# Mixture of experts on one core: the up of expert e+1 placed ahead of the down of expert e, with its weight loads reordered

### Which function is being tuned?

```python
def moe_ffn(h, router_w, router_b, w_gate_up, b_gate_up, w_down, b_down):
    logits = (h @ router_w).astype(jnp.float32) + router_b.astype(jnp.float32)
    top_logit, top_idx = lax.top_k(logits, TOP_K)
    gate = jax.nn.softmax(top_logit, axis=-1)
    ...
    def expert_block(args):
        xe, e = args
        gu = xe @ w_gate_up[e] + b_gate_up[e]
        gt, up = jnp.split(gu, 2, axis=-1)
        gt = jnp.minimum(gt, SWIGLU_LIMIT)
        up = jnp.clip(up, -SWIGLU_LIMIT, SWIGLU_LIMIT)
        act = (up + 1.0) * (gt * jax.nn.sigmoid(SWIGLU_ALPHA * gt))
        return act @ w_down[e] + b_down[e]
    ...
    return jnp.einsum('nk,nkd->nd', gate.astype(y.dtype), y)
```

### Which lines change?

On TensorE the up of e+1 now runs ahead of the down of e. The late blocks are split: `late_up` of e follows the down of e-1, and `late_down` of e follows the down of e; blocks past the first run in a loop of their own after all experts. SyncE follows with `refill_up(e + 1)`, which loads the up weights of e+3, and then `refill_down(e)`, which loads the down weights of e+1. The six matmuls that added the down bias ahead of the experts are gone: the turned gates and the bias are placed in `gT` and `ysb`, and the first combine adds them. The gates are worked out after routing, and VectorE and ScalarE loops follow the new order. The store of the delta state is issued by ScalarE instead of GpSimd, and the last part of that state is written later. Only new lines are shown where an old loop gave way to another.

```diff
         gates = take(NT, E + 1)
-        flags = take(E * LATER).bitcast(I32)
+        flags = take(E * LATER + 1).bitcast(I32)
+        late_g = take(N)
         bias_at = at[0]
...
@@ -412,36 +415,70 @@
             blocks = sp.alloc_register("sp_blocks")
             sp.reg_mov(blocks, 0)
 
-            def refill(e, p, up_too=True):
+            downs = sp.alloc_register("sp_downs")
+            sp.reg_mov(downs, 0)
+
+            def refill_up(e, p):
 
                 later = sp.value_load(flags[0:1, bass.ds(e * LATER, 1)], min_val=0, max_val=1)
                 with sp.If(later):
                     sp.reg_add(blocks, blocks, 1)
+                    sp.wait_ge(sem("late_h_mm"), sp.snap(blocks))
+                    sp.sem_inc(sem("late_released"), 1)
+                for r in range(KD // 2):
+                    sp.wait_ge(sem("h_mm"), KD // 2 * e + (r + 1))
+                    load_gu(e + 2, p, (r,))
+
+            def refill_down(e):
+
+                later = sp.value_load(flags[0:1, bass.ds(e * LATER, 1)], min_val=0, max_val=1)
+                sp.wait_ge(sem("y_mm"), e + 1)
+                sp.sem_inc(sem("late_released"), 1)
+                with sp.If(later):
+                    sp.reg_add(downs, downs, 1)
+                    sp.wait_ge(sem("late_y_mm"), sp.snap(downs))
+                    sp.sem_inc(sem("late_released"), 1)
+                load_dn(e + 1)
+
+            refill_up(0, 0)
+            with expert_loop(sp, 0, E // 2 - 2) as i:
+                for p in range(2):
+                    refill_up(2 * i + p + 1, 1 - p)
+                    refill_down(2 * i + p)
+            refill_up(E - 3, 1)
+            for e in range(E - 4, E - 1):
+                refill_down(e)
+            later = sp.value_load(flags[0:1, bass.ds((E - 2) * LATER, 1)], min_val=0, max_val=1)
+            with sp.If(later):
+                sp.reg_add(blocks, blocks, 1)
+                sp.sem_inc(sem("late_released"), 1)
+            sp.wait_ge(sem("h_mm"), KD // 2 * (E - 1))
+            with sp.If(later):
+                sp.wait_ge(sem("late_h_mm"), sp.snap(blocks))
+                sp.sem_inc(sem("late_released"), 1)
+            sp.dma_start(fg, final_g.rearrange("(o n) -> o n", o=1).to_broadcast([P, D])).then_inc(sem("ld_fg"), 16)
+            later = sp.value_load(flags[0:1, bass.ds((E - 1) * LATER, 1)], min_val=0, max_val=1)
+            with sp.If(later):
+                sp.reg_add(blocks, blocks, 1)
+                sp.sem_inc(sem("late_released"), 1)
+
+
...
-                    if up_too:
-                        sp.wait_ge(sem("late_h_mm"), sp.snap(blocks))
-                        sp.sem_inc(sem("late_released"), 1)
-                if up_too:
-                    for r in range(KD // 2):
-                        sp.wait_ge(sem("h_mm"), KD // 2 * e + (r + 1))
-                        load_gu(e + 2, p, (r,))
-                sp.wait_ge(sem("y_mm"), e + 1)
-                sp.sem_inc(sem("late_released"), 1)
-                with sp.If(later):
-                    sp.wait_ge(sem("late_y_mm"), sp.snap(blocks))
-                    sp.sem_inc(sem("late_released"), 1)
-                load_dn(e + 1)
-
-            with expert_loop(sp, 0, E // 2 - 1) as i:
-                for p in range(2):
-                    refill(2 * i + p, p)
-            refill(E - 2, 0, up_too=False)
-            sp.dma_start(fg, final_g.rearrange("(o n) -> o n", o=1).to_broadcast([P, D])).then_inc(sem("ld_fg"), 16)
+                                sp.sem_inc(sem("late_released"), 1)
             for i, t in enumerate(LAST_ORDER):
                 sp.wait_ge(sem("y_out"), i + 1)
                 out = y_prompt[t * P:(t + 1) * P] if t < 2 else y_sample
...
@@ -518,9 +557,6 @@
                 pool.tensor_tensor(zf, zf, hp[t][:, 0], ALU.subtract).then_inc(sem("parts"), 1)
                 pool.wait_ge(sem("cast"), 2 * t + 2)
                 pool.tensor_tensor(hp[t][:, 2], zf, hp[t][:, 1], ALU.subtract).then_inc(sem("parts"), 1)
-                if t == 0:
-                    pool.wait_ge(sem("s_s_done"), H)
-                    pool.dma_start(delta_s.rearrange("s h k v -> k (s h) v"), s0).then_inc(sem("s_s_out"), 16)
             pool.wait_ge(sem("cast"), 2 * NT - 1)
             pool.tensor_tensor(z2, z2, za[P - NS:P], ALU.subtract).then_inc(sem("parts"), 1)
             for name, value in FRONT_STORES:
...
-            act.wait_ge(sem("gates_mm"), 2)
-            act.activation(gmT[0:E, NP:N], ps[0:E, 0, NP:N], ACT.Copy).then_inc(sem("gmT_ready"), 1)
-
+            act.wait_ge(sem("s_s_done"), H)
+            act.dma_start(delta_s.rearrange("s h k v -> k (s h) v"), s0).then_inc(sem("s_s_out"), 16)
...
+                    late_up(act.snap(blocks))
+                    act.reg_add(blocks, blocks, 1)
+
+            def late_downs(e):
+
+                later = act.value_load(flags[0:1, bass.ds(e * LATER, 1)], min_val=0, max_val=1)
+                with act.If(later):
+                    late_down(act.snap(downs))
+                    act.reg_add(downs, downs, 1)
+
+            def sigmoid(e):
+
+                act.wait_ge(sem("clamped"), e + 1)
+                act.activation(actb, tmp, ACT.Sigmoid, scale=ALPHA).then_inc(sem("sig"), 1)
+
+            def keep_y(e, p):
+
+                act.wait_ge(sem("y_mm"), e + 1)
+                act.activation(ysb[SLOTS * p:SLOTS * (p + 1), 0], ps[0:SLOTS, 2, :], ACT.Copy)
+                act.activation(ysb[SLOTS * p:SLOTS * (p + 1), 1], ps[SLOTS:P, 2, :],
+                               ACT.Copy).then_inc(sem("y_ready"), 1)
+
+            def keep_act(turned):
+
+                act.wait_ge(sem("t_mm"), turned)
+                act.activation(actT, heads(1, P, P), ACT.Copy).then_inc(sem("gt_ready"), 1)
+
+            def odd(i, a, b):
+
+                sigmoid(b)
+                keep_y(a, 0)
+                keep_act(3 * i + 2)
+                act.wait_ge(sem("t_mm"), 3 * i + 3)
+                act.activation(gT, ps[:, 0, 0:N], ACT.Copy).then_inc(sem("gt_ready"), 1)
+                late_downs(a)
+                late_ups(b)
 
             act.wait_ge(sem("routed"), 1)
...
-                                    act.reg_add(blocks, blocks, 1)
+            sigmoid(0)
+            act.wait_ge(sem("gates_mm"), 1)
+            act.activation(gmT[0:E], ps[0:E, 2, 0:N], ACT.Copy).then_inc(sem("y_ready"), 1)
+            keep_act(1)
+            late_ups(0)
+            with expert_loop(act, 0, E // 2 - 1) as i:
+                odd(i, 2 * i, 2 * i + 1)
+                sigmoid(2 * i + 2)
+                keep_y(2 * i + 1, 1)
+                keep_act(3 * i + 4)
+                late_downs(2 * i + 1)
+                late_ups(2 * i + 2)
+            odd(E // 2 - 1, E - 2, E - 1)
+            keep_y(E - 1, 1)
+            late_downs(E - 1)
...
-                    pe.matmul(summed(t, c), gmT[0:E, tok(t)], bdn[0:E, c * 512:(c + 1) * 512],
-                              start=False, stop=False).then_inc(sem("bd_mm"), 1)
+                return pe.transpose(ps[0:E, 2, tok(t)], gates[rows(t), t, 0:E], ident[rows(t), rows(t)])
 
             pe.wait_ge(sem("top_ready"), NT)
 
@@ -1090,15 +1158,6 @@
                 i = pe.matmul(ps[:, 1, NT * E:(NT + 1) * E], late_ones[rows(t)], mask[rows(t), t],
                               start=(t == 0), stop=(t == NT - 1))
             i.then_inc(sem("slots_mm"), 1)
-            pe.wait_ge(sem("gates_ready"), 2)
-            turn_gates(0)
-            turn_gates(1).then_inc(sem("gates_mm"), 1)
-            pe.wait_ge(sem("gmT_ready"), 1)
-            bias(0)
-            pe.wait_ge(sem("gates_ready"), NT)
-            turn_gates(2).then_inc(sem("gates_mm"), 1)
-
...
@@ -1164,23 +1223,23 @@
                 pe.wait_ge(sem("late_xg_ready"), m + 1)
                 up(LATE, [ps[LATE * q:LATE * (q + 1), 0, :] for q in range(4)], late_xg, sel[p],
                    gu[p], None, sem("late_h_mm"))
-
-            def late_down(m):
-
                 pe.wait_ge(sem("late_act_ready"), m + 1)
-                for j in range(4):
-                    turn(heads(1, P, 2 * LATE)[:, j], spread(actb[0:2 * LATE], j))
                 for c in range(2):
                     for t in range(NT):
-                        i = pe.matmul(ps[2 * LATE * c:2 * LATE * (c + 1), 0, tok(t)], pg[rows(t), t, 1],
-                                      ident[rows(t), rows(t)], start=True, stop=True)
+                        pe.matmul(ps[2 * LATE * c:2 * LATE * (c + 1), 2, tok(t)], late_pg[rows(t), t],
+                                  ident[rows(t), rows(t)], start=True, stop=True)
+                for j in range(4):
+                    i = turn(heads(1, P, 2 * LATE)[:, j], spread(actb[0:2 * LATE], j))
                 i.then_inc(sem("late_t_mm"), 1)
                 pe.wait_ge(sem("late_gt_ready"), m + 1)
+
+            def late_down(m):
+
                 for k in range(4):
                     for c in range(2):
                         for a in range(2):
                             q = 2 * c + a
```

(212 more changed lines are left out.)

123 lines of the change are left out of this document (29 added, 94 removed).

### Where does the old version spend its time?

How to read it: one execution, slowest core, us unless ns; L and a number is a source line. 1 busy time by engine, 2 the same in 40 slices (tenths; PEclk the granted TensorE clock), 3 DMA queues, 4 the chain that set the end, 5 groups by cost and what they waited for, 6 DMA issues and landing times.

```text
span 1454.9 us, 18015 instructions
## 1 busy us (share of the span) xinstructions
PE 1336.0 (92%) x6784; PEld 643.7 (44%) x6785; DVE 397.5 (27%) x972; ACT 203.4 (14%) x337; POOL 76.3 (5%) x62
## 2 busy tenths in 40 slices
PE   6997996996999899999998899999999999998986
PEld 4775765894454333333343334334334333333332
DVE  2497557335361101201111102101201211021103
ACT  2111153210030101111010101011111011010102
POOL 5302001002130000000000000000000000000000
PEclk9998997987989999999998999999999999999999
DMA  9658312014469999999976899999999999999731
GB/s 228 148 141 79 114 58 58 1 59 168 177 244 427 381 418 413 428 429 427 430 327 272 350 392 430 429 428 428 430 427 430 428 428 428 429 428 429 336 131 38
DMA packets 41370, 445.50 MB, mean 306 GB/s; under 512 B 5392, under 2 KB 6560, under 8 KB 16528
## 3 DMA queue, kind: packets, MB, share of 16 engines
q1 hardware_dynamic: 38240, 436.95, 74.9%
q0 software_dynamic: 2368, 5.82, 1.6%
q10 hardware_dynamic: 720, 2.12, 0.7%
HBM read 440.47 MB, written 4.39 MB: 306 GB/s over the span
## 4 chain that ended last, share of the span: by engine, by line
PE 78%; DMA 12%; DVE 4%; ACT 2%; issue 2%; POOL 0%; ACTq 0%; SPq 0%; DVEq 0%
PE ps L1132 26%; PE ps L1147 15%; PE ps L774 10%; DMA arena<-in_w_down 10%; PE ps L1106 6%; PE ps L1154 4%; PE ps L993 2%; DMA arena<-in_w_main 1%; PE ps L986 1%; PE ps L880 1%; PE ps L1127 1%; PE ps L913 1%; PE ps L904 1%; PE ps L916 1%; PE ps L932 1%
## 5 line engine op out<-in xcount | busy, mean ns | idle before, releaser
L1132 PE MATMUL ps<-arena 128*64 128x512 f32 (+1 forms) x2176 | 467.7, 605 | 0.0
L1132 PEld LDWEIGHTS ps<-arena 128*64 128x64 f32 (+1 forms) x2176 | 155.8, 138 | 292.7 <-issue 287.4
L1147 PE MATMUL ps<-arena 128*64 128x512 f32 x1024 | 236.3, 613 | 34.7 <-ACT arena L716 18.4
L1605 DVE TENSOR_SCALAR arena<-ps 128x512 f32<-128x512 f32 (+1 forms) x34 | 23.5, 691 | 767.7 <-PE ps L1132 767.7
L774 PE MATMUL ps<-arena 128*128 128x320 f32 x576 | 161.7, 444 | 14.5 <-DMA arena<-in_w_main 8.9
L1147 PEld LDWEIGHTS ps<-arena 128*64 128x64 f32 x1024 | 74.1, 140 | 175.3 <-issue 160.7
L774 PEld LDWEIGHTS ps<-arena 128*128 128x128 f32 x576 | 112.4, 196 | 63.4 <-issue 19.3
L1106 PE MATMUL ps<-arena 128*128 128x128 bf16 (+1 forms) x1216 | 99.9, 220 | 1.5 <-ACT arena L714 1.5
L1106 PEld LDWEIGHTS ps<-arena 128*128 128x128 bf16 x1216 | 73.5, 98 | 38.9 <-issue 15.9
L712 ACT ACTIVATE arena<-arena 128x512 f32<-128x512 f32 x32 | 20.2, 630 | 458.6 <-DVE arena L1605 458.6
L1154 PE MATMUL ps<-arena 128*128 128x512 f32 (+1 forms) x204 | 80.2, 609 | 1.3 <-ACT arena L722 1.3
(11 more groups left out here) (300 smaller groups left out, 944.9 us busy)
## 6 DMA issues: line engine op xcount, KB each, us to landing
arena<-in_w_gate_up SPq DMA_DIRECT2D x128, 2048.0 KB, 19.5
arena<-in_w_down SPq DMA_DIRECT2D x64, 2048.0 KB, 14.5
arena<-in_w_main SPq DMA_DIRECT2D x40, 512.0 KB, 3.7
arena<-in_w_merge_out SPq DMA_DIRECT2D x1, 3072.0 KB, 10.1
arena<-in_w_conv_out POOLq DMA_DIRECT2D x1, 2048.0 KB, 10.5
arena<-in_w_delta_out SPq DMA_DIRECT2D x1, 2048.0 KB, 7.8
out_delta_s<-arena POOLq DMA_DIRECT2D x1, 2048.0 KB, 29.6
arena<-in_xT SPq DMA_DIRECT2D x1, 1280.0 KB, 6.7
```

Source lines behind the costliest of these rows:

```text
L1132: m = pe.matmul(outs[q], tokens[:, k // 4, k % 4], w[:, k, q * 512:(q + 1) * 512], start=False, stop=(k == KD - 1))
L1147: m = pe.matmul(ps[SLOTS * c:SLOTS * (c + 1), 2, :], actT[:, k % 4, a:a + SLOTS], dn[:, k, c * 512:(c + 1) * 512], start=(k == 0), stop=(k ...
L1605: ts(tmp[0:n], gate, LIMIT, None, ALU.min).then_inc(clamped, 1)
```

### How long did it take before?

| what | value |
|---|---|
| time, median of 3 runs (lowest, highest) | 1460.29 us (1457.76, 1460.63) |
| the profiled execution: its time, and the span of its trace | 1457.01 us, 1454.9 us |
| busy share of the span: PE, DVE, ACT, POOL | 92%, 27%, 14%, 5% |
| read from and written to HBM over the span | 440.47 MB, 4.39 MB |
| mean rate over the span | 306 GB/s |
| mean granted TensorE clock | 0.955 |

### What was expected?

Transfers, at 428 GB/s and a DMA share of 1.00, were taken to bound most of the experts, but not the end. The terms -7 - 6 + 5 = -8 us gave 1451 us, in a range of 1438 to 1463.

### Faster or slower?

The kernel now needs 1.2% more time.

The changed kernel takes 1475.65 us (median of 4 runs, 1472.45 to 1478.14) against 1459.45 us of the kernel before: a ratio of 1.0116, with a 95% interval of 1.0092 to 1.0140. It is slower by about 1%, less than 2% but clear of the noise. The profiled execution, the slowest of the four, has a span of 1476.3 us, with a mean granted clock of 0.947.

A forecast was written before the change was run, and what follows sets the result against it.

The forecast's parts named there:

- 7 us back at the start of the experts: Start of experts and a few more slow stretches: buffers released sooner and bias matmuls gone give about 7 us back.
- 6 back around the late block of expert 10: Middle expert's late block: 23.5 us lost in two dips; TensorE with fewer waits avoids most of the second, 6 us back.
- 5 lost at the end: Last experts: the last down load of about 10 us is bare, less a useless 5 us gather that goes; 5 us charged.
- case for slower: Held up loads make each of two late experts 10 us dearer, later state store delays first weights: 1470 us; slower 0.19.
- two ups ahead of the first down release buffers sooner: Start of experts: with the bias matmuls gone, part of the claimed gain of about 7 us.

### Why was the prediction wrong?

The prediction was 8 us faster, from three terms: 7 us back at the start of the experts, 6 back around the late block of expert 10, 5 lost at the end. The change is 16.2 us slower by the medians. In the traces, counted from the front's last state matmul and by the bytes moved, the three terms came out as 18 us lost by 130 MB (the start), nothing given back from there to 200 MB (the late block), and 4.7 lost behind 386 MB (the end). The step that failed is the first. It counted on buffers that come free sooner and on a TensorE with fewer waits, and gave no price to waits that the new program brings. Of its 18 us, 12 go when TensorE's loop is written out, 4 more when the store of the delta state is put back, and 2 are left.

**The main cause.** TensorE waits at the back edge of its own loop over pairs of experts, the jump from the end of a pass to its start, by all signs until instructions are loaded. In the changed kernel three waits of 13.6 us together stand at the first three back edges (3.30, 3.65 and 3.10 us of it after the last semaphore has come), and one of 3.0 us in the middle of the first pass, behind skipped late blocks. In each of the four one 16 KB piece of the queue that loads instructions comes in, and TensorE goes on 1.9 to 2.2 us after it has landed; the back edge after expert 7 has neither wait nor piece. The up after a back edge with a wait begins at the lower of the two granted clocks (0.50 from 602 to 604 us) and takes 15.1 to 15.4 us instead of 13.73. With the loop written out, and the same work in the same order, the kernel took 1462.83 us, a ratio to the kernel before of 1.0011 (0.9986 to 1.0037) where the changed kernel has 1.0116 (1.0092 to 1.0140). By the traces this takes 14.7 of the 22.7 us away. The written-out program also leaves out the tests for a late block where there is none, but running them is not the cost: in the looped program passes with these tests cross the back edge in 0.13 us, at 720 us for one. How much of the gain is the back edge and how much the jumps over skipped late blocks, which went with the tests, no run shows. The Trainium skill has a rule for this, in "Runtime: NRT & Kernel Launch", section "Instruction fetch mechanics": instructions come in blocks of 16 KiB and ahead of time only in sequence, and a taken branch out of what is held makes the engine wait for a load. The trace agrees in the waits at the back edge (3.1 to 3.65 us) and in the 16 KB pieces within them; by the rule alone the later passes should wait as well, and they don't. Why the code is loaded again around the second and third back edge in one trace and not in that of another program with the same loop is open, and so is whether those pieces are TensorE's, which only their timing tells.

**The kernel before waits too.** Over the whole span waits of this kind before an up (the profile calls them "issue": the engine waits for nothing that it shows) come to 17.4 us in the changed kernel and to 15.3 in the kernel before. What differs is the place: up to 760 us the kernel before has 4.3 of them, and the other 11.0 stand at or behind its two late blocks. What those cost it is not known, as the old order was not run with its loop written out.

**The loss is kept because TensorE carries it into the late block.** The delay is made before 130 MB have moved, and it is the same 18 us at 130, 200 and 386 MB. The late up of expert 10, for which SyncE holds the next up weights, starts 366.9 us after the last state matmul in the changed kernel, 350.6 in the kernel before and 349.0 with the loop written out. From 200 to 386 MB every kernel takes 434 or 436 us, about 428 GB/s, so nothing is won back there. The prediction priced the start by the transfers alone. But until the late block TensorE sets the pace as much as the transfers do (a pair of experts takes it 58.1 us in the kernel before, and the transfers, by an estimate from 428 GB/s, 58.8), and most of what TensorE waits is paid.

**The store.** The prediction named the later store of the delta state only in its case for slower. It does cost: it lands at 452.3 instead of 447.0 us, SyncE holds the last quarter of the first up weights until then, and 440 to 460 us moves at 310 instead of 423 GB/s. Moved alone in the old kernel it made the trace 7.7 us longer; taken back in the changed one it made it 4.0 us shorter, with the loop and with the loop written out. The medians don't resolve it: a ratio of 1.0027 (0.9995 to 1.0059) in the old kernel, 1475.83 against 1475.65 us in the changed one, 1461.24 against 1462.83 with the loop written out.

**The first up without a down beside it.** With two ups in a row the activation of expert 0 is bare (nothing runs beside it), and the down buffer of expert 0 comes free 27 us later (502.35 instead of 475.48 us); 500 to 520 us moves at 252 GB/s. The prediction said that two ups ahead of the first down release buffers sooner; they release the down's later. With the store early and the first pair put in the old order the dip moved to 560 to 580 us (246 GB/s) and the time didn't fall (1481.56 us, a ratio of 1.0132 with an interval of 1.0057 to 1.0207). That the dip is the price of getting from one order to the other, paid wherever that is done, is argued from this and not shown: in that trace the waits of "issue" were longer too. With the loop written out the same dip is milder (351 GB/s).

**The other two terms.** In the changed kernel the late block gives nothing back, as TensorE comes late to it. With the loop written out and the store early, the kernel is 2 us behind the old one at 130 MB and 6 us ahead at 200 MB: 8 us given back where 6 were forecast, and the second dip behind the block is gone (423 instead of 292 GB/s from 820 to 840 us). But the kernel before has two waits of "issue" just there (3.80 and 3.22 us), so how much of the 8 is the order isn't separated. The end costs 4.7 us in the changed kernel, near the 5 forecast, and 8 in the kernel written out with the store early, with the last down load bare for 8.7 to 9.0 us. Putting the last pair back in the old order took the bare wait away and saved 1.6 us by the trace, since other work became bare instead. The case for slower, 1470 us, came near the measured time by another way: it charged 10 us to each late expert, and the loss was made before the first of them; only its later store was there.

**What is left of the idea.** The new order does what it is meant to: without the waits for code a pair takes 56.0 to 56.2 us of TensorE instead of 58.1. But by an estimate an expert's weights need 29.4 us at 428 GB/s, 58.8 a pair, so 2 us of TensorE are worth nothing where the transfers are saturated. With the loop written out and the store early the ratio is 1.0008 (0.9986 to 1.0029): no gain and no loss against the old order in its loop. Against the old order written out the new one was not measured.

### What carries over to other kernels?

A new order of a loop is also a new program, and its instructions may have to be loaded: look in the waits for "issue" ahead of the first instruction after the back edge, over the whole span and in both kernels, and write the loop out as a test before blaming the order, in the old program as well. Reordering work on an engine buys nothing where the transfers are saturated, so price it in the stretches that are not, and there by the engine's own pace too. When an engine change moves a store, follow what is queued behind it in program order on the issuing engine.

### What did the runs show of the hardware?

The wait at the back edge is not the same in every pass: in the changed kernel 3.30, 3.65 and 3.10 us after the downs of experts 1, 3 and 5, and 0.13 after expert 7. It isn't the same in the traces of two programs with the same loop either: with only the last pair after the loop edited, the wait after the down of expert 3 was 0.13 us. Whether it changes from one execution of a program to the next isn't known; what hints at it is that the two written-out programs spread by 7 and 8 us over 11 executions each, and the kernel before, measured beside them, by 16 over 21.

A wait goes with a load of instructions: in the changed kernel each of the three has one 16 KB piece of the instruction queue in it, and TensorE goes on 2.0 to 2.2 us after that has landed. The amount alone doesn't make the wait: a longer, written-out program had no wait of "issue" before an up but the 0.8 us ahead of its loop, though the queue brought 44 pieces from 430 to 1456 us against 14 in the changed kernel. An up that follows such a pause is 1.4 to 1.7 us longer: it begins at a granted clock of 0.50, the lower level, and the 20 us show 0.91.
